# Contiguous scratch for the state-space stage, a ring of five slots, and eight rooms for the tiles of the final norm

### Which function is being tuned?

```python
h = rms_norm(x, g_mix[l])
z = h @ w_in[l]
y_conv = conformer_conv(c_val, c_gate, ...)      # 31 taps, LayerNorm, silu
y_ssm = s5_ssm(s_in, ...)                        # 32 groups of 16 channels, 64 states
y_cat = concatenate([rms_norm(y_conv, ...), rms_norm(y_ssm, ...)])
x = x + y_cat @ w_out[l]
h = rms_norm(x, g_ffn[l])
x = x + hierarchical_moe(h, ...)                 # 32 experts, two for each token
return rms_norm(x, g_final)
```

### What was edited?

The scratch of the state-space input and output is laid out as it lies on the 128 partitions: for each block of four groups, partition (step, channel), group, chunk. The two turn tables become one tensor. To make that possible the host permutes the state-space columns of `w_in`, `glu_w`, `w_out`, the gains and biases. In the stage, input and turns are loaded for each slot, into a ring of five slots; each slot's output is stored by itself; and TensorE takes the drive of slot m+2 ahead of the output of slot m. The final norm gets two rooms more, so that all eight loads are issued one after the other.

```diff
-        s=dram("ssm_input", [SW, T8, NK]),
+        s=dram("ssm_input", [SW // (4 * GC), P, 4, NK]),
-        y=dram("ssm_output", [SW, T8, NK]),
+        y=dram("ssm_output", [SW // (4 * GC), P, 4, NK]),
-        twc=dram("turn_cos", [P, GRP, NK]),
-        tws=dram("turn_sin", [P, GRP, NK]),
+        tw=dram("turns", [P, GRP, 2, NK]),
...
-                sp.dma_start(s_v[n], s_out[:, :, :]).then_inc(s_stored, 16)
+                for t in range(2):
+                    sp.dma_start(s_v[T8 - 1 - n][t], s_out[t * 64:(t + 1) * 64]).then_inc(s_stored, 16)
...
-                for i, name in enumerate(("twc", "tws")):
-                    pool.dma_start(scratch[name].rearrange("p (u g) m -> u p g m", g=UG)[n], turn[:, i]).then_inc(turns_st, 16)
+                for i in range(2):
+                    to = scratch["tw"].rearrange("p (u g) i m -> u i p g m", g=UG)[n]
+                    pool.dma_start(to[i], turn[:, i]).then_inc(turns_st, 16)
...
-        inp = sb("inp", [P, 2, SG, NK])
+        RING = 5
+        inp = sb("inp", [P, RING, 2, NK])
-        twc, tws = sb("twc", [P, 2, SG, NK]), sb("tws", [P, 2, SG, NK])
+        tw = sb("tw", [P, RING, 2, 2, NK])
-        y = sb("y", [P, 2, SG, NK])
+        y = sb("y", [P, 2, 2, NK])
...
-            def load_in(n):
-                half = n % 2
-                wait(sp, y_done, (n - 1) * PR)
-                sp.dma_start(w12[:, half], whole("w12", n)).then_inc(in_loaded[half], 16)
-                for s in range(T8 if n else T8 // 2):
-                    load_inp(sp, n, s)
+            def load_w(n):
+                wait(sp, driven, (n - 1) * PR)
+                sp.dma_start(w12[:, n % 2], whole("w12", n)).then_inc(w_loaded[n % 2], 16)
+
+            def load_in(m):
+
+                sp.dma_start(inp[:, m % RING], scratch["s"][m // PR][:, m % PR * 2:m % PR * 2 + 2]).then_inc(in_loaded[m % RING], 16)
+
+            def load_turns(m):
+                sp.dma_start(tw[:, m % RING], scratch["tw"][:, 2 * m:2 * m + 2]).then_inc(turn_loaded[m % RING], 16)
...
+            for m in range(1, SLOTS):
+                p = m - 1 + RING
+                sp.wait_ge(y_done, m)
+                if p < SLOTS:
+                    load_in(p)
+                    load_turns(p)
+                if (m + 3) % PR == 0 and (m + 3) // PR < BLOCKS:
+                    load_w((m + 3) // PR)
+                if m % PR == 0 and m // PR + 1 < BLOCKS:
+                    load_out(m // PR + 1)
+                if m in (3, 6):
+                    load_toep(m // 3 + 1)
+                    load_u(m // 3 + 1)
...
-            out_of(0)
-            drive_of(2)
-            bank(0)
-            for m in range(1, SLOTS):
+            for m in range(SLOTS):
                 for i in banks_in[m]:
                     bank(i)
-                out_of(m)
                 if m + 2 < SLOTS:
                     drive_of(m + 2)
+                out_of(m)
...
-                if q == PR - 1:
-                    act.wait_ge(y_copied, m + 1)
-                    for s in range(0 if n < BLOCKS - 1 else T8 // 2, T8):
-                        store_y(act, n, s, y_stored[half])
+                act.wait_ge(y_copied, m + 1)
+                act.dma_start(scratch["y"][m // PR][:, m % PR * 2:m % PR * 2 + 2], y[:, side]).then_inc(y_stored[side], 16)
...
+        more = sb("more", [P, 2, 2 * D])
...
+        def pair_of(g):
+
+            return weights.raw[:, g] if g < weights.PIECES else more[:, g - weights.PIECES]
...
-            for g in range(weights.PIECES):
-                sp.wait_ge(w_lo, LAST * weights.PIECES + (g + 1))
+            for g in range(PAIRS):
+                if g < weights.PIECES:
+                    sp.wait_ge(w_lo, LAST * weights.PIECES + (g + 1))
                 load_tiles(g)
-            for g in range(PAIRS):
-                for i in (2 * g, 2 * g + 1):
-                    sp.wait_ge(made, i + 1)
-                    sp.dma_start(outs[i], tile_of(i)).then_inc(stored, 16)
-                if g + weights.PIECES < PAIRS:
-                    sp.wait_ge(stored, 32 * (g + 1))
-                    load_tiles(g + weights.PIECES)
+            for i in range(TT):
+                sp.wait_ge(made, i + 1)
+                sp.dma_start(outs[i], tile_of(i)).then_inc(stored, 16)
```

More of the change, by code:

```diff
@@ L349, in _ @@
             sp.dma_start(d_cols[:, :], ssm_d).then_inc(bc_in, 16)
-            s_v = scratch["s"].rearrange("(c p) s k -> s p c k", p=P)
+            s_v = scratch["s"].rearrange("(c t) (s i) g k -> s t (i g) c k", t=2, i=GC)
             def store_pair(m):
@@ L376, in _ @@
             sp.wait_ge(st_pair, 48 * GRP // PAIR)
-            sp.wait_ge(s_stored, 16 * T8)
+            sp.wait_ge(s_stored, 32 * T8)
             sp.wait_ge(u_stored, 16 * T8)
@@ L564, in scaled @@
                     dve.wait_ge(factor_done, n + 1)
-                    wait(dve, s_stored, n * 16)
+                    wait(dve, s_stored, n * 32)
                 if j >= 2:
@@ L776, in convolution_and_ssm @@
         o = sb("o", [P, NB, 32])
-        yt, yc = sb("yt", [P, NK, T8]), sb("yc", [P, 2, T8, NK])
+        yt, yc = sb("yt", [P, NK, T8]), sb("yc", [P, T8, NK])
         p_o = [ps("p_o0"), ps("p_o1")]
@@ L781, in convolution_and_ssm @@
         turned, product, copied, back, made = (sem(n) for n in ("turned", "product", "copied", "back", "made"))
-        stored = [sem("stored0"), sem("stored1")]
-        inp = sb("inp", [P, 2, SG, NK])
+        stored = sem("stored")
+        RING = 5
+        inp = sb("inp", [P, RING, 2, NK])
         w12 = sb("w12", [P, 2, SG, P + NS])
@@ L792, in convolution_and_ssm @@
         e1, e2 = sb("e1", [P, 2, 2, NK + 1]), sb("e2", [P, 2, 2, NK + 1])
-        y = sb("y", [P, 2, SG, NK])
+        y = sb("y", [P, 2, 2, NK])
         p_in = [ps(f"p_in{i}") for i in range(4)]
         p_y = [ps("p_y0"), ps("p_y1")]
-        in_loaded, turn_loaded, out_loaded = ([sem(f"{n}{half}") for half in range(2)]
-                                              for n in ("in_loaded", "turn_loaded", "out_loaded"))
+        in_loaded, turn_loaded = ([sem(f"{n}{i}") for i in range(RING)] for n in ("in_loaded", "turn_loaded"))
+        w_loaded, out_loaded = ([sem(f"{n}{half}") for half in range(2)] for n in ("w_loaded", "out_loaded"))
         e_cleared = sem("e_cleared")
@@ L800, in convolution_and_ssm @@
         e_done, y_done, y_copied, o2_done = sem("e_done"), sem("y_done"), sem("y_copied"), sem("o2_done")
-        y_stored, y_stored_sp = [sem("y_stored0"), sem("y_stored1")], sem("y_stored_sp")
+        y_stored = [sem("y_stored0"), sem("y_stored1")]
         block = ctx.enter_context(nc.Block())
-        IN_LOADS, TURN_LOADS, OUT_LOADS = T8 + 1, 2, T8 + 1
+        OUT_LOADS = T8 + 1
         FAST = 20
@@ L819, in placed_in @@
         def placed_in(m):
-            if m == 0:
+            if m == 1:
                 return 1
-            t = tile_ending(m)
+            t = tile_ending(m - 1)
             return t + 2 if t is not None and t + 2 < CT else None
[L826 to L834, removed]
         def clear_toep(engine, half, first, end):
@@ L846, in place_tile @@
             engine.wait_ge(cleared, min(t, 1) + 1)
-            engine.wait_ge(cleared_dve, 1)
+            engine.wait_ge(cleared_dve, min(t, 1) + 1)
             wait(engine, product, (t - 1) * BANKS)
@@ L890, in load_out @@
                 sp.dma_start(o1[:, half], whole("o1", n)).then_inc(out_loaded[half], 16)
+            load_w(0)
             load_in(0)
@@ L895, in _ @@
             load_toep(0)
-            load_out(0)
             load_u(0)
@@ L899, in _ @@
             load_turns(1)
-            load_out(1)
+            load_out(0)
+            load_w(1)
+            load_in(2)
+            load_turns(2)
+            sp.dma_start(bias[:, :], conv_b).then_inc(b_in, 16)
             load_toep(1)
             load_u(1)
[L903 to L916, removed]
+            load_in(3)
+            load_turns(3)
+            load_out(1)
+            load_in(4)
+            load_turns(4)
+            for m in range(1, SLOTS):
[11 more added lines that the diff above has]
+                    load_u(m // 3 + 1)
         @block.tensor
@@ L938, in drive_of @@
                 if q == 0:
-                    pe.wait_ge(in_loaded[half], (n // 2 + 1) * 16 * IN_LOADS)
+                    pe.wait_ge(w_loaded[half], (n // 2 + 1) * 16)
+                pe.wait_ge(in_loaded[m % RING], (m // RING + 1) * 16)
                 wait(pe, b_done, m - 1)
@@ L944, in drive_of @@
                                                 w12[:, half, 2 * q + g, part * NS:part * NS + P],
-                                                inp[:, half, 2 * q + g, :], start=True, stop=True)
+                                                inp[:, m % RING, g, :], start=True, stop=True)
                 last.then_inc(driven, 1)
@@ L957, in out_of @@
                     to = p_y[side][:, g * NK:(g + 1) * NK]
```

(94 more changed lines are left out.)

### Where does the old version spend its time?

The page is one execution under the profiler, slowest core; times in us unless marked ns, Lnnn a source line. Parts: engine busy times, 40 slices in busy tenths (PEclk is TensorE's granted clock), DMA queues, the critical chain, the costliest instruction groups (busy, mean ns, idle before and its releaser), DMA issues.

```text
span 1872.2 us, 32317 instructions
## 1 busy us (share of the span) xinstructions
PE 1623.1 (87%) x11107; PEld 1488.1 (79%) x11108; DVE 1117.5 (60%) x1687; ACT 825.3 (44%) x1024; POOL 616.5 (33%) x887
## 2 busy tenths in 40 slices
PE   7999999377954999999639999999999999999970
PEld 7989999376844888788539898989899999999970
DVE  7676553353427567666446655574655888666664
ACT  3421121123425343333226555564655776656562
POOL 0776785332224225565222221212122121212120
PEclk9999999697976998989769999999999999999995
DMA  8624422756546223322357787795888999888886
GB/s 278 209 105 170 155 70 98 183 146 186 177 148 204 97 90 116 98 91 102 118 220 267 254 276 257 262 376 151 282 253 277 376 403 390 284 263 267 285 273 251
DMA packets 131076, 398.24 MB, mean 213 GB/s; under 512 B 34494, under 2 KB 69696, under 8 KB 104000
## 3 DMA queue, kind: packets, MB, share of 16 engines
q1 hardware_dynamic: 104272, 329.97, 48.8%
q0 software_dynamic: 20224, 58.87, 12.6%
q10 hardware_dynamic: 6512, 8.51, 1.5%
HBM read 311.30 MB, written 85.99 MB: 212 GB/s over the span
## 4 chain that ended last, share of the span: by engine, by line
PE 32%; issue 5%; DVE 5%; DMA 4%; ACT 2%; DVEq 2%; POOL 0%; ACTq 0%; SPq 0%; POOLq 0%
PE moe_p_y L2261 4%; PE moe_p_y L2264 4%; PE moe_p_y L2262 4%; DVE expert_lo L1726 3%; PE moe_p_g0u L2246 3%; PE moe_p_g0u L2248 3%; PE moe_p_g0u L2247 3%; PE moe_p_x L2238 2%; PE moe_p_g L2248 1%; PE moe_p_u L2248 1%; ACT expert_hi L1722 1%; PE moe_p_g L2247 1%; PE moe_p_u L2247 1%; PE moe_p_u L2246 1%; PE moe_p_g L2246 1%
## 5 line engine op out<-in xcount | busy, mean ns | idle before, releaser
L1726 DVE TENSOR_TENSOR expert_lo<-expert_raw,expert_hi 128x2048 fp32r<-128x2048 f32 x192 | 430.6, 2285 | 58.5 <-ACT expert_hi L1722 29.3
L1722 ACT CAST expert_hi<-expert_raw 128x2048 fp32r<-128x2048 f32 x192 | 362.4, 1915 | 14.9 <-PE moe_p_u L2248 7.5
L705 PE MATMUL proj_p_z<-proj_x_hi,proj_w_hi 128*128 128x256 f32 x768 | 223.5, 291 | 13.9 <-DVE proj_x_lo L553 13.9
L706 PE MATMUL proj_p_z<-proj_x_lo,proj_w_hi 128*128 128x256 f32 x768 | 219.3, 286 | 0.0
L707 PE MATMUL proj_p_z<-proj_x_hi,proj_w_lo 128*128 128x256 f32 x768 | 219.1, 285 | 0.0
L2246 PE MATMUL moe_p_g0u<-expert_hi,moe_xh 128*128 128x256 f32 x736 | 210.5, 286 | 1.5 <-DVE moe_xl L2119 1.5
L2247 PE MATMUL moe_p_g0u<-expert_hi,moe_xl 128*128 128x256 f32 x736 | 206.4, 280 | 0.0
L2248 PE MATMUL moe_p_g0u<-expert_lo,moe_xh 128*128 128x256 f32 x736 | 206.4, 280 | 0.0
L705 PEld LDWEIGHTS proj_p_z<-proj_x_hi,proj_w_hi 128*128 128x128 f32 x768 | 149.2, 194 | 20.5 <-issue 19.6
L2261 PE MATMUL moe_p_y<-expert_hi,moe_hh 128*128 128x512 f32 x368 | 153.0, 416 | 7.5 <-DVE moe_hl L2130 7.4
L2009 POOL DMA_INDIRECT residual<-moe_y,moe_ids_s x45 | 76.5, 1700 | 244.4 <-ACT moe_y L2050 238.3
(11 more groups left out here) (427 smaller groups left out, 4149.1 us busy)
## 6 DMA issues: line engine op xcount, KB each, us to landing
expert_raw<-in_experts SPq DMA_DIRECT2D x192, 1024.0 KB, 7.9
ffn_input<-mix_h SPq DMA_DIRECT2D x17, 512.0 KB, 3.9
proj_x_sb<-in_x SPq DMA_DIRECT2D x8, 1024.0 KB, 8.2
mix_x_sb<-in_x SPq DMA_DIRECT2D x16, 512.0 KB, 5.1
residual<-mix_x SPq DMA_DIRECT2D x16, 512.0 KB, 2.7
expert_raw<-residual SPq DMA_DIRECT2D x8, 1024.0 KB, 8.3
out<-expert_raw SPq DMA_DIRECT2D x16, 512.0 KB, 7.1
proj_x_raw<-in_x_turned SPq DMA_DIRECT2D x7, 1024.0 KB, 5.3
```

Source lines behind the costliest of these rows:

```text
L705: nc.tensor.matmul(o, whi, x_hi[:, half, c], start=start, stop=False)
L706: nc.tensor.matmul(o, whi, x_lo[:, half, c], start=False, stop=False)
L1722: self.nc.scalar.copy(self.hi[:, u], self.raw[:, u]).then_inc(self.hi_done, 1)
L1726: tensor_tensor(self.lo[:, u], self.raw[:, u], self.hi[:, u].bitcast(FP32), ALU.subtract).then_inc(self.lo_done, 1)
```

### How long did it take before?

| | before |
|---|---|
| median of 3 runs | 1872.94 us (1869.64 to 1874.75) |
| the profiled execution, time | 1873.66 us |
| its span in the profile | 1872.2 us |
| TensorE busy, mean granted clock | 1623.1 us, 0.925 |
| VectorE, ScalarE, GpSimd busy | 1117.5, 825.3, 616.5 us |
| DMA moved | 398.24 MB, mean 213 GB/s |

### Faster or slower?

The edit saved 3.0% of the run time.

| | before | after |
|---|---|---|
| median | 1873.85 us (4 runs, 1869.64 to 1882.02) | 1817.89 us (4 runs, 1814.70 to 1824.29) |
| ratio, 95% interval | | 0.9701 (0.9658 to 0.9743) |
| the profiled span | 1872.2 us | 1816.1 us |
| start of convolution and state-space stage | 340.94 us | 342.72 us |
| length of this stage, to the first VectorE work of the mixing | 219.93 us | 174.00 us |

The kernel became 3.0% faster. The four stretches add up to the whole difference of the spans: +1.8 us, -45.9 us, -1.4 us and -10.5 us make -56.0 us, of 56.1. The stage gave four fifths of it.

The account below looks back on a forecast made before the run. No engine was taken as full in the stage; work stood still for data. From 1873 us, 20 in the stage and 9 in the final norm were subtracted, giving 1844 us, between 1824 and 1859.

Parts of the forecast that it names:

- the stage's 20 us: Convolution and state-space stage: about 20 us of waits go, 2 at the start and 2 at the last store.
- some 60 us of waits: Stage: waits for state input 24.2 us, turns 7.9 once, output products' weight load 29.2; not all on one chain.
- the chunk kernels or weights: Stage: probable cause given for the 29.2 us the output products' weight load stands on issue.
- the last store: End of the stage: 2 of the about 20 us saved were placed here.
- TensorE's own work stays: Stage: TensorE's work remains; it was busy 109 us of the first 156 at a granted clock of 0.82.
- Loads asked for four slots ahead: Stage: input and turns run four slots ahead, formerly fetched behind the block two before; part of the 20 us.
- The drive ahead of the output: Stage: drive of slot m+2 issued ahead of outputs of slot m; part of the 20 us, no separate size.
- The start of the stage: Start of the convolution and state-space stage: 2 of the about 20 us saved.
- The final norm: Kernel's end: eighth pair lands near 1835 us, not 1845.8; stores press behind loads, so 9 of 10.5 us saved.
- The way to a slower kernel: Projection: 1 KB turn-table stores cost eight rounds 8 us each, ending 38 us later, kernel 1882 us; slower had chance 0.05.

### Why was the prediction wrong in size and right in direction?

The forecast was 1844 us, between 1824 and 1859, as 1873 less 20 us in the convolution and state-space stage and less 9 us in the final norm. The kernel took 1817.89 us.

**The main cause of the outcome is the layout of the state-space input and output in HBM, which turned many small transfers into few large ones.** The kernel before with this layout alone (and the two turn tables as one tensor), and loads asked for as late as ever, has a stage of 184.57 us for 219.93, 35.4 of the 45.9 us that the whole change takes there; the kernel took 1842.27 us, a ratio of 0.9845 (0.9820 to 0.9870). Of TensorE's waits it was chiefly the one behind ScalarE's stores that went, from 21.3 to 1.7 us; its wait for input fell only from 24.2 to 20.2. Its busy time fell by 8.5 us. The early requests and what else was changed add the other 10.6 us of the stage, and the two rooms more of the final norm another 10.5 us.

**The step that failed is the stage's 20 us.** They were set against some 60 us of waits without a sum, and the stage lost 45.9. Behind them stands a wrong reading of one wait. The output products' weight load stood 29.2 us on what the view calls issue, from 341 to 505 us, and the prediction put this down to the chunk kernels or weights, that is to loads. It was no load. 16.5 us of it were the first output, which waited for GpSimd, as its matmul's row says; the other 12.7, and 9.4 us of the matmuls' own waits after 505 us, lay behind ScalarE. After each block it issued eight stores of 64 KB, 3.65 to 5.91 us, and behind them in its queue stood a copy of 1.26 us that gives the next output its weights; TensorE began 0.1 us after that copy each time. With only this copy moved ahead of the stores, TensorE's wait named issue, 21.3 us from 340 to 550 us, fell to 0.3, the stage to 203.78 us and the kernel to 1857.10. The prediction named that 64 stores became 16, but gave only the last store a price, 2 us. With the input and the turn tables alone in the new layout, the stage took 207.15 us and the kernel 1857.88, so of the two, each alone, neither is shown to be worth more. Mending one brings the other out: with the copy moved and the small loads left, the wait for input grew from 24.2 to 38.5 us.

**"TensorE's own work stays" was wrong too.** Its busy time in the stage fell from 149.41 to 140.97 us for the same 840 records. Behind a gap of 4.83 us a drive's matmuls took 3.78 us at a granted clock of 0.50, without one 1.89 us at 1.00; with fewer gaps the granted clock of the stage rose from 0.82 to 0.87. So waits were worth more than their length: idle and busy time together fell by 45.9 us, 37.5 and 8.4.

**Loads asked for four slots ahead** were counted as a gain, and by TensorE's waits are one. With everything but the layout (three rooms of a block each for input and turns, the new order and the new start with them) the stage took 195.69 us, and after the stage's first load TensorE waited for no input. But 17.5 us of waiting behind the stores stayed, and the layout takes 21.7 us more.

**The drive ahead of the output** was named among the gains, and none is shown: with the output ahead again and all else of the change kept, the kernel took 1810.56 us, ratio 0.9688 (0.9665 to 0.9711) for the change's 0.9701 (0.9658 to 0.9743).

**The start of the stage**, put at 2 us, shows more in the trace and would have been no gain alone. GpSimd no longer clears a Toeplitz room for 6.92 us ahead of the first slot, and with the change the first output and bank 0, the first bank of the convolution, are done 28.2 us into the stage for 40.0. With the new start alone the second output was 6.8 us ahead, the third 0.7, and the kernel took 1875.11 us, ratio 1.0016 (0.9989 to 1.0042): later slots wait in any case.

**The final norm was right.** Named were 9 us; from the first load to the end it takes 54.22 us for 64.73, 10.5 less. No run has the two rooms alone, but the three traces with them take 54.1 to 54.3 us there and the five without 64.7 to 65.3. The eighth pair is squared 26.0 us behind the first load's issue where it had been 38.4; that would be 1833.4 us in the trace of before, and the forecast was a landing near 1835. The stores do press at the end, as was said: GpSimd's last scatter waits for the store of the last tiles and starts 1.7 us behind the last expert's rows (1808.60 us for 1806.93), where it had been 0.9.

**The way to a slower kernel did not come.** It was a projection that ends later because GpSimd stores the turn tables in smaller pieces. The turns' stores in pieces of 1 KB take 0.79 us of GpSimd each for 0.59 and 0.55, and GpSimd waits for them 31.0 us in all for 29.8. GpSimd keeps 21.9 of its 26.2 us to spare at the end of the projection, which comes 1.8 us later. A small price is not excluded: the projection ends at 341.4 to 346.3 us in the five traces with the one turn tensor and at 340.9 to 341.8 in the three without.

### What carries over to other kernels?

Count what each compute engine's queue issues, and what stands behind it: a store that nobody waits for delays everything that follows it on that engine, for as long as it takes to issue. A wait that the profile calls issue is to be followed to the engine that gives the last semaphore, line by line, before it is put down to a load; the row of the matmul may name an engine where the row of its weight load says only issue. Where two queues are late at once, mending one brings the other out, so they are best priced together.

### What did the runs show of the hardware?

Issuing is not free for the engine that issues: eight stores of 64 KB took ScalarE from 3.65 to 5.91 us, 0.46 to 0.74 us each, while one of them lands after 3.7 us. Work that stands ahead of them in the queue does not wait: with the copy of the weights moved ahead, it starts at 386.12 us in one block, and the first store is issued beside it, from 386.13. The Trainium skill's page "DMA: Bandwidth & Descriptors", in its section "Issuing engines are not separate DMA queues", says that issuing from several engines saves only the time to initiate a DMA, which it calls usually small beside the DMA itself. By these rows it is an eighth to a fifth of one small transfer, and eight in a row are as long as a transfer or longer; what it cost here is the work that stood behind it: with a copy of 1.26 us a block moved ahead of the stores, the stage of convolution and state-space model took 16.2 us less and the kernel's median 14.3.
